# Last feed-forward of an eight-core encoder trunk in full precision: two column tiles of 64 tokens in place of split operands

### What does this kernel compute?

```python
def swiglu(h, w_gate, w_up, w_down):
    return (jax.nn.silu(h @ w_gate) * (h @ w_up)) @ w_down
...
    x = x + rmsnorm(y, g[3])
    f2 = swiglu(rmsnorm(x, g[4]), ffn_w_gate[i, 1], ffn_w_up[i, 1], ffn_w_down[i, 1])
    x = x + 0.5 * rmsnorm(f2, g[5])
```

### Which lines change?

The last feed-forward makes no split operand any more. All of its 66 units are now `WHOLE`: PE reads them from the slots they landed in, in plain float32. The activations are kept once, in float32, for the 64 own tokens (`x_own`, `hs_own`), and stand in 64 columns of the array. Two k blocks are computed side by side: the even block goes to the lower column tile (output on partitions 0 to 63), the odd one to the upper tile (64 to 127), each with its own weights streaming. The fold that added the `lo` part to the `hi` part now adds even to odd blocks. The `lo` work of the activations goes away on DVE. Down units are used two at a time (`down_pair`), after both have landed. The slot of each unit is free when PE has used it.

```diff
-WHOLE = [B_F[OWN_FFN] + at + KT * WIDE // UNIT - 1 for at in GATE_AT[1:] + UP_AT[:NC - 1]]
-WHOLE += [B_F[OWN_FFN] + at + KT * WIDE // UNIT - 2 for at in GATE_AT[1:]]
+WHOLE = range(B_F[OWN_FFN], B_END)
...
 def splits_to(u):
-    return u + 1 - sum(v <= u for v in WHOLE)
+    return min(u + 1, WHOLE[0])
...
@@ scalar: boundary @@
-                    toks = slice(0, TQ)
+                    to, toks = xs_hi[:, k, :], slice(0, TQ)
                     if p == BEFORE[OWN_FFN]:
-                        toks = OWN
-                        if k >= WHOLE_K:
-                            act.activation(xs_whole(k)[:, OWN], xs_turned(k)[:, OWN], ACT.Copy,
-                                           scale=consts[:, g:g + 1]).then_inc(whole_ready, 1)
-                    act.activation(xs_hi[:, k, toks], xs_turned(k)[:, toks], ACT.Copy,
+                        to, toks = x_own[:, k, :], OWN
+                    act.activation(to, xs_turned(k)[:, toks], ACT.Copy,
                                    scale=consts[:, g:g + 1]).then_inc(xs_hi_ready, 1)
@@ scalar: tok_round @@
+                if f == OWN_FFN:
+                    act.activation(hs_own[:, c % 2, 0:w // P, :], turned_h(c)[:, :, OWN], ACT.Copy).then_inc(tok_lo, 1)
+                    return
@@ vector: boundary @@
+                if p == BEFORE[OWN_FFN]:
+                    add_quarter(p, 2)
+                    add_quarter(p, 3)
+                    inverse(2 * p + 1)
+                    return
@@ vector: tok_ffn @@
-                        if u == round_at(f, c) and c < NC - 1:
+                        if u == round_at(f, c) and c < NC - 1 and f != OWN_FFN:
                             tok_rest(f, c)
@@ tensor @@
+            def halves(bank, first, second, start, stop):
+
+                for rows, (own, weight) in ((LO, first), (OWN, second)):
+                    ins = pe.matmul(ps[rows, bank, :], own, weight, start=start, stop=stop)
                 return ins
+            def landed_unit(u):
+
+                src, landed, value = slot_of(u)
+                pe.wait_ge(landed, value)
+                return src
@@ tensor: tok_project @@
+                    if f == OWN_FFN:
+                        src, k = landed_unit(u), 2 * n
+                        if c == 0:
+                            pe.wait_ge(xs_hi_ready, KT * BEFORE[f] + k + 2)
+                        ins = halves(bank, (x_own[:, k, :], src[:, 0:WIDE]), (x_own[:, k + 1, :], src[:, WIDE:UNIT]),
+                                     n == 0, n == KT // 2 - 1)
+                        k += 1
@@ tensor: tok_down @@
+                if f == OWN_FFN:
+                    for b in range(first, last, 2):
+                        down_pair(c, b, c == 0 and b == 0, False).then_inc(unit_used, 2)
+                    return
+            def down_pair(c, b, start, stop):
+
+                u = B_F[OWN_FFN] + DOWN_AT[c] + b
+                units = landed_unit(u), landed_unit(u + 1)
+                for h in range(2):
+                    cols = slice(h * WIDE, (h + 1) * WIDE)
+                    ins = halves(h, *((hs_own[:, c % 2, b + n, :], units[n][:, cols]) for n in range(2)), start, stop)
+                    if stop and h == 0:
+                        ins.then_inc(y_half, 1)
+                return ins
...
```

More of the change, by code:

```diff
@@ L309, in build @@
                 with ExitStack() as use:
+                    use.enter_context(nc.sbuf_tensor("h_tok_room", [P, 2, WIDE], F32))
+                    hs_own = sb("hs_own", [P, 2, WIDE // P, CHUNK], F32, use)
+                with ExitStack() as use:
                     q_tok = sb("q_tok", [P, D], F32, use)
@@ L1200, in tok_round @@
                 act.wait_ge(tok_turned, e + 1)
-                toks = OWN if f == OWN_FFN else slice(0, TQ)
-                act.activation(hs_hi[:, c % 2, 0:w // P, toks], turned_h(c)[:, :, toks], ACT.Copy).then_inc(tok_hi, 1)
+                if f == OWN_FFN:
+                    act.activation(hs_own[:, c % 2, 0:w // P, :], turned_h(c)[:, :, OWN], ACT.Copy).then_inc(tok_lo, 1)
+                    return
+                act.activation(hs_hi[:, c % 2, 0:w // P, :], turned_h(c)[:, :, :], ACT.Copy).then_inc(tok_hi, 1)
             def tok_ffn(f):
@@ L1872, in boundary @@
                     g = gain_col(*PRE[p], k)
[L1873 to L1877, removed]
+                    dve.scalar_tensor_tensor(out=xs_lo[:, k, :], in0=xs_turned(k), scalar=consts[:, g:g + 1],
+                                             in1=xs_hi[:, k, :].bitcast(F32), op0=ALU.mult,
                                              op1=ALU.subtract).then_inc(xs_lo_ready, 1)
@@ L1923, in tok_rest @@
                 blocks = slice(0, w // P)
[L1924 to L1928, removed]
+                dve.tensor_tensor(hs_lo[:, c % 2, blocks, :], turned_h(c)[:, :, :],
+                                  hs_hi[:, c % 2, blocks, :].bitcast(F32), ALU.subtract).then_inc(tok_lo, 1)
             def tok_ffn(f):
                 for u in range(1 if f else 2, FFN_UNITS - HELD_DVE[1]):
-                    if u == round_at(f, NC - 1):
+                    if u == round_at(f, NC - 1) and f != OWN_FFN:
                         tok_rest(f, NC - 1)
@@ L2240, in out_unit, with last_units @@
                 ins.then_inc(unit_used, 1)
-            def last_units(u, blocks, src, start, own=False):
+            def last_units(u, blocks, src, start):
                 pe.wait_ge(lo_split, splits_to(u + 1))
@@ L2246, in last_units @@
                     for n, block in enumerate(blocks):
[L2247 to L2252, removed]
+                        ins = three(ps[:, h, :], weights(u + n)[0], block_cols(u + n, h, WIDE), src, block,
+                                    start and n == 0, n == 1, swap=True)
                         if h == 1:
@@ L2413, in tok_project @@
                     u = B_F[f] + first + n
-                    if u in WHOLE:
-                        src, landed, value = slot_of(u)
-                        pe.wait_ge(landed, value)
+                    if f == OWN_FFN:
[5 more added lines that the diff above has]
+                        k += 1
                     else:
                         pe.wait_ge(lo_split, splits_to(u))
[L2419 to L2425, removed]
-                                pe.wait_ge(xs_lo_ready, KT * BEFORE[f] + k + 1)
[L2427 to L2433, removed]
+                        for b in range(UNIT // WIDE):
+                            k = n * (UNIT // WIDE) + b
+                            if c == 0:
+                                pe.wait_ge(xs_lo_ready, KT * BEFORE[f] + k + 1)
+                            ins = three(ps[:, bank, :], weights(u)[0], block_cols(u, b, WIDE), XS, (ALL, k), k == 0,
+                                        k == KT - 1, swap=True)
                     ins.then_inc(unit_used, 1)
@@ L2458, in tok_down @@
                     for h in range(2):
[L2459 to L2463, removed]
-                    ins.then_inc(unit_used, 1)
+                        ins = three(ps[:, h, :], weights(u)[0], block_cols(u, h, WIDE), HS, (ALL, c % 2, b),
+                                    c == 0 and b == 0, False, swap=True)
+                    ins.then_inc(unit_used, 1)
+            def down_pair(c, b, start, stop):
[7 more added lines that the diff above has]
+                return ins
             def tok_ffn(f):
@@ L2486, in tok_ffn @@
                 pe.wait_ge(tok_lo, NC * (f + 1))
+                if f == OWN_FFN:
+                    down_pair(NC - 1, 0, False, True).then_inc(unit_used, 2)
+                    return
                 last_units(B_F[f] + DOWN_AT[NC - 1], [(ALL, (NC - 1) % 2, b) for b in range(CHUNKS[NC - 1] // P)], HS,
[L2488 removed]
+                           False)
             def turn_queries(g):
```

13 lines of the change are left out of this document (2 added, 11 removed).

### What does the profiler show before the change?

How to read it: one execution, slowest core, us unless ns; L and a number is a source line. 1 busy time by engine, 2 the same in 40 slices (tenths; PEclk the granted TensorE clock), 3 DMA queues, 4 the chain that set the end, 5 groups by cost and what they waited for, 6 DMA issues and landing times.

```text
span 831.5 us, 11656 instructions; the slowest of 8 cores (827.3 to 831.5 us)
## 1 busy us (share of the span) xinstructions
PE 793.4 (95%) x4289; PEld 666.9 (80%) x4289; DVE 664.8 (80%) x973; ACT 514.2 (62%) x753; POOL 4.3 (1%) x21
## 2 busy tenths in 40 slices
PE   5999899999999999999999989999999999889995
PEld 4877899999998888898788767888888887656652
DVE  4699899999997222259598779999899998689886
ACT  5554554455583232346735669888898888787865
POOL 0000000000000000000000000000000000000000
PEclk9999999999999999999999999999999999999997
DMA  7612333333344333325747999999999999999992
GB/s 209 177 52 76 96 108 103 103 102 102 102 140 108 109 96 106 102 76 154 218 146 203 280 285 294 332 336 321 334 321 335 324 329 322 340 333 327 332 321 75
DMA packets 50809, 171.08 MB, mean 206 GB/s; under 512 B 5432, under 2 KB 8760, under 8 KB 50752
## 3 DMA queue, kind: packets, MB, share of 16 engines
q1 hardware_dynamic: 50752, 170.33, 65.8%
HBM read 170.05 MB, written 0.26 MB: 205 GB/s over the span
## 4 chain that ended last, share of the span: by engine, by line
PE 76%; DVE 11%; ACT 5%; DMA 4%; issue 3%; SPq 0%; DVEq 0%; ACTq 0%
PE ps L2027 68%; DVE w_lo L1317 3%; PE ps L2033 3%; DMA deep_mix<-stream 2%; ACT w_hi L777 2%; DMA raw<-stream 1%; PE ps L2428 1%; DVE tail_lo L1317 1%; DVE xn L1434 1%; PE ps L2446 1%; DMA consts<-consts_in 1%; DVE xt L1836 1%; DVE oc_lo L1463 1%; PE ps L2397 0%; DVE ta L1421 0%
## 5 line engine op out<-in xcount | busy, mean ns | idle before, releaser
L1317 DVE TENSOR_TENSOR w_lo<-raw,w_hi 128x1024 fp32r<-128x1024 f32 (+1 forms) x96 | 113.9, 1200 | 65.9 <-ACT w_hi L777 64.6
L777 ACT ACTIVATE w_hi<-raw 128x1024 fp32r<-128x1024 f32 (+1 forms) x96 | 97.8, 1037 | 68.3 <-PE ps L2027 56.9
L2027 PE MATMUL ps<-oc_hi,w_hi 128*128 128x256 f32 x448 | 127.8, 285 | 3.4 <-DVE sums L1506 1.9
L2027 PE MATMUL ps<-oc_hi,w_lo 128*128 128x256 f32 x448 | 127.5, 285 | 0.0
L2027 PE MATMUL ps<-oc_lo,w_hi 128*128 128x256 f32 x448 | 127.4, 284 | 0.0
L2027 PEld LDWEIGHTS ps<-oc_hi,w_hi 128*128 128x128 f32 x448 | 86.6, 193 | 4.1 <-DVE w_lo L1493 2.8
L2027 PEld LDWEIGHTS ps<-oc_lo,w_hi 128*128 128x128 f32 x448 | 86.7, 194 | 0.0
L2027 PEld LDWEIGHTS ps<-oc_hi,w_lo 128*128 128x128 f32 x448 | 86.7, 193 | 0.0
L2027 PE MATMUL ps<-w_hi,xs_hi 128*128 128x512 f32 (+1 forms) x180 | 72.3, 401 | 5.1 <-DVE xs_lo L1876 2.1
L2027 PE MATMUL ps<-h_hi,w_hi 128*128 128x512 f32 (+1 forms) x198 | 72.6, 367 | 0.0
L2027 PE MATMUL ps<-h_hi,w_lo 128*128 128x512 f32 (+1 forms) x198 | 72.4, 366 | 0.0
(11 more groups left out here) (335 smaller groups left out, 1826.1 us busy)
## 6 DMA issues: line engine op xcount, KB each, us to landing
raw<-stream SPq DMA_DIRECT2D x65, 512.0 KB, 12.5
deep_mix<-stream SPq DMA_DIRECT2D x56, 512.0 KB, 18.0
raw<-gate_up SPq DMA_DIRECT2D x41, 512.0 KB, 5.3
deep_x<-stream SPq DMA_DIRECT2D x38, 512.0 KB, 17.6
deep_x_hi<-stream SPq DMA_DIRECT2D x36, 512.0 KB, 18.6
deep_x_lo<-stream SPq DMA_DIRECT2D x36, 512.0 KB, 18.5
spare<-stream SPq DMA_DIRECT2D x18, 512.0 KB, 18.1
raw<-down SPq DMA_DIRECT2D x16, 512.0 KB, 4.3
```

Of the source, the lines that this page charges most:

```text
L777: act.activation(hi[:, at, cols], src[:, cols], ACT.Copy).then_inc(hi_split, 1)
L1317: dve.tensor_tensor(lo[:, at, cols], src[:, cols], hi[:, at, cols].bitcast(F32), ALU.subtract).then_inc(lo_split, 1)
L2027: ins = pe.matmul(dst, lhs, rhs, start=start and n == 0, stop=stop and n == 2)
```

### How fast was the old version?

| | us |
|---|---|
| median of 3 runs (lowest, highest) | 832.63 (832.52, 833.21) |
| the profiled execution, device time | 833.25 |
| its span (slowest core, 3) | 831.5 |
| spans of the eight cores | 827.3 to 831.5 |
| PE busy | 793.4 (95%) |
| DVE busy | 664.8 (80%) |
| ACT busy | 514.2 (62%) |

### What happened to the run time?

New time over old: 0.9947, so faster.

| | before | after |
|---|---|---|
| median of 10 runs | 833.31 us | 828.85 us |
| ratio after to before (95% interval) | | 0.9947 (0.9937 to 0.9957) |
| the profiled execution | 833.25 us | 828.08 us |
| its span (slowest core) | 831.5 (core 3) | 826.4 (core 2) |
| last landing on that core | 816.6 | 815.8 |

The change takes 4.5 us off (833.31 - 828.85); forecast were 4.9 and a time of 827.7, range 825.8 to 831.2.

What follows compares the result with a forecast made beforehand. The weight stream until 816.6 us, then a tail, bounds the kernel. The tail's end at 825.9 plus 0.7 for the clock gives span 826.6, 4.9 under 831.5; 832.63 - 4.9 = 827.7 us, range 825.8 to 831.2.

Steps and rivals of the forecast that it cites:

- The bound and its price: Last feed-forward: the weight stream bounds until 816.6 us, then a tail of 14.9 us that the change can shorten.
- the middle is worth nothing by itself: Middle of the last stage: making PE faster there is worth nothing by itself.
- The cost of a unit: On PE in the last stage: 0.86 us with tiles side by side; 1.72 if one after the other (rival, 6%).
- The estimate by that share: Unit on PE at a two-tile speed-up of 1.59: 1.08 us, last pair 2.2, forecast 828.1 in place of 827.7.
- The stage's middle: From 734.90 PE wants 57 us plus some 2.5 of transposes, meets the landings at about 762, then waits.
- The transfers: Unit 24 loads at about 735.9 without a hole; last landing stays 816.6, at most 1 us off; hole rival 4%.
- My latest harmless start: Load of unit 24: only a start later than 742.7, 7 us away, would leave a hole in the stream.
- The tail: Core 3 after unit 63 lands at 814.03: last pair ends 818.5, second bank from 818.7, plus 7.2 unchanged: 825.9.
- The clock: Last pair at 1.2 GHz on a late core costs 1.7, 0.7 added; rival, half clock throughout the landing-bound part, 833.5: 6%.

Runs made afterwards that it cites:

- The two partial kernels: Kernel before with only the last six units in the new form: 0.9952 in its second run; changed kernel with those six in the old form: 0.9985.
- the half load: Changed kernel with units 24 to 65 of the last feed-forward loaded only in their first 512 columns: spans 807.0 and 809.3 us on cores 0 and 1.
- the first run with the last six units alone: Kernel before with only down units 60 to 65 read as landed in two column tiles: no ratio, tails 14.3 and 14.0 us on cores 0 and 1.
- the late-slot run: Changed kernel, loads from unit 24 on waiting until PE has used unit n - 12, not n - 24: no ratio, spans 828.7 and 825.3 us.
- units used one by one: Changed kernel with the last hidden chunk turned earlier and each down unit's column halves on the two tiles: ratios to before 0.9926 and 0.9920.

### Why was the prediction right, and the steps that missed?

**The bound and its price.** Right. The last landing hardly moved (816.6 and 815.8 on the slowest cores of the two profiles, 812.9 to 816.5 and 811.4 to 815.8 over all eight), and the gain is the shorter tail. The two partial kernels and the half load bear the sentence that the middle is worth nothing by itself to within 1.3 us. It was put too strongly all the same: it holds as long as PE keeps up. With the split form it had about no slack, as the first run with the last six units alone shows, where the stream was further ahead and PE decided. The 99% busy PE in the earlier trace rows was the sign of it.

**The cost of a unit.** Right, at the end of the range that line 2528 pointed to: 0.86 us, over a whole stage, against 1.72 with one tile. The speed-up that the Trainium skill gives in "TensorE: Matmul & The Clock Gate", "Measured speedup vs the span model" (2.38 for three column tiles, short of three) did not carry over as a share to two tiles of 64 columns in plain float32, which gave the full factor of two; the measurement decides. The estimate by that share, 828.1, would still have been in the range, since a unit of 1.08 us is less than a landing.

**The stage's middle.** PE was to meet the stream at about 762; it is busy to 765 without a pause. DVE and ACT are below a third busy over the whole stretch to 817, as said. PE busy between 736 and 817 was 65.6 us against the 60 I named; a part of the difference is the drain, which counts as busy when a unit stands alone (1.08 us for 0.86), a part the two stretches at half clock described below.

**The transfers.** Unit 24 was issued at 735.56 (forecast 735.9) and no hole opened. My latest harmless start, 742.7, left out one spacing of 1.6 us and took 5.3 us for the load where it was 5.0; the late-slot run gives 748.0 + 1.6 - 5.0 = 744.6. The error was on the safe side.

**The tail.** Right in its steps, and near in its size by two errors against each other. For core 3 I had the last landing at 816.6 and at full clock 9.3 us behind it. On core 2 the last unit landed at 815.8, 0.8 earlier, and the tail with full clock in its last steps is 9.8, as cores 1, 5, 6 and 7 show: 0.5 longer. Half of that lies ahead of ACT's copy, which came 2.5 us after the landing of unit 63 (core 7: 812.99 and 815.47) where I had 2.3, half behind the second fold (7.4 in place of 7.2). That these two nearly cancel is luck.

**The clock.** This is the term with the wrong place. I put half clock on the last pair of some late core and 0.7 us on the sum. In the profile all eight cores did drop to 0.50, for one to three stretches of 3.4 or 6.8 us between 765 and 816. On the slowest one the second of its two stretches, 811.5 to 814.8, met the pairs of down 4: 5.35 us for 16 records in place of 3.44. The last pair ran at full clock, 1.94 with its drain, and it was not on the chain, which goes over ACT's table load. On core 0 half clock lasted through both pairs:

```profile
807.78 6.63 PE ps L2024 x16
```

What this costs at the end is seen in the tails: 9.8 on the four cores named above, 10.5 on the slowest, 11.2 and 11.7 on cores 0 and 4, where half clock lasted until 813.8 and 815.7. So it cost 0.7 us on the slowest core, the very size allowed for, but in the pairs before the last one. That it was not 1.4 or 1.9 is luck as well: on cores 0 and 4 the last unit had landed at 813.4 and 813.8, so that they were not the slowest.

### What carries over to other kernels?

When the last transfer decides the end, measure each core's span from the last landing: with units used one by one that number was 7.9 on all 16 cores of two profiles, where the spans scattered from 820.6 to 826.1, and it tells variants apart that no ratio here does. Cut what stands between landing and product; rounding work that costs nothing in the middle of a stream is on the path for its last units. In this stage two column tiles make full precision affordable with 64 tokens, and giving them the halves of one block's columns is better by the tails (7.9 against 9.3) than giving them two blocks: nothing waits for a second transfer, and no sum is left.

### What did the runs show of the hardware?

- Two column tiles of 64 columns, each fed with its own 512 columns of plain float32, start a pair of records every 0.43 us, as one full-width record does (738.10, 738.96, 739.82 for the units), and with all in one tile a stage of the same work kept PE busy for 85.59 of 86.00 us.
- A PE that waits between units lost its clock now and then and got it back: on core 2 of the changed kernel at 17.71 busy of 25.00 us the granted clock was 1.00 for the stretch, and it was 0.87 over the next 27 us, with two stretches of 3.4 us at 0.50. With units used one by one the granted clock stayed at full from 801 us until the last products on every core, in both of its profiles (mean clock 0.993 to 0.999).
- A stream that ran dry for 7.8 us came back to its full pace at once: the first unit took 5.0 us and the next 41 took 67.3, as many as in the kernel before without a hole.
- The granted clock was at times neither 1.00 nor 0.50 but 0.81, with PE busy without a pause: for two stretches of 15 us in the run with half the bytes (15.00 busy of 15.00 in both), and from 762 to 777 on cores 0 and 1 of the first run with the last six units.
- How far a core's stream is ahead of PE differs from run to run of one kernel: in the two runs with the last six units the last landing came 78.4 and 78.9 us after the stage's first product in one and 83.1 to 85.3 in the other. A profile of few cores can so name a bound that is not that of the usual run.
